# Expert retrieval: u and v rows gathered as one 8 KB row, weights and diagonals slot by slot

**Profiler page.** The page is one execution under the profiler, slowest core; times in us unless marked ns, Lnnn a source line. Parts: engine busy times, 40 slices in busy tenths (PEclk is TensorE's granted clock), DMA queues, the critical chain, the costliest instruction groups (busy, mean ns, idle before and its releaser), DMA issues. The chain is left out here.

```text
span 9253.9 us, 95340 instructions
## 1 busy us (share of the span) xinstructions
PE 7315.0 (79%) x31078; PEld 4507.4 (49%) x31078; DVE 4618.2 (50%) x10131; ACT 1801.1 (19%) x3910; POOL 3234.3 (35%) x3073
## 2 busy tenths in 40 slices
PE   6888888889867676776678888889898677666766
PEld 2777776745433222222237777777454322222322
DVE  1555544550375555555525554555304755555555
ACT  1232222210111111111112222221101111111111
POOL 0001001100027777777601100101000377777775
PEclk8999998999988888888889999999998888888888
DMA  3000000112139999999830000001111499999997
GB/s 136 16 9 9 9 9 10 30 35 60 42 107 372 349 366 352 350 363 347 317 131 9 9 9 9 13 14 30 39 52 49 171 367 349 347 357 346 368 336 283
DMA packets 627068, 1521.21 MB, mean 164 GB/s; under 512 B 56546, under 2 KB 285560, under 8 KB 626808
## 3 DMA queue, kind: packets, MB, share of 16 engines
q0 software_dynamic: 368640, 1342.34, 39.0%
q1 hardware_dynamic: 257600, 174.74, 6.2%
q10 hardware_dynamic: 568, 0.22, 0.0%
HBM read 1513.43 MB, written 3.67 MB: 164 GB/s over the span
## 5 line engine op out<-in xcount | busy, mean ns | idle before, releaser
L1793 PE MATMUL ps<-arena 128*128 128x512 f32 x5120 | 2622.3, 671 | 1118.9 <-ACT arena L1686 1116.8
L1793 PEld LDWEIGHTS ps<-arena 128*128 128x128 f32 x5120 | 1075.0, 215 | 2667.7 <-ACT arena L1686 1356.4
L1732 DVE CUSTOM_DVE_ANT_0 arena<-arena 128x1024 f32<-128x1024 f32 x1280 | 1555.5, 1227 | 1314.6 <-DMA arena<-peer_u,arena 1295.0
L424 PE MATMUL ps<-h,w 128*128 128x512 f32 x5056 | 1474.9, 452 | 310.0 <-issue 131.1
L1667 POOL DMA_INDIRECT arena<-peer_v,arena x1280 | 1437.9, 1123 | 417.9 <-issue 339.7
L1667 POOL DMA_INDIRECT arena<-peer_u,arena x1280 | 1373.8, 1073 | 514.6 <-issue 329.3
L424 PEld LDWEIGHTS ps<-h,w 128*128 128x128 f32 x5056 | 811.9, 199 | 966.4 <-issue 903.1
L690 POOL MEMSET arena<- 64x640 f32 (+1 forms) x80 | 44.7, 559 | 1853.0 <-POOLq L83 1849.4
L1764 ACT ACTIVATE arena<-arena 128x4 f32<-128x4 f32 x320 | 66.1, 207 | 2949.1 <-DVEq L1737 2949.1
L966 DVE TENSOR_TENSOR arena<-ps,level 128x512 f32<-128x512 f32 (+1 forms) x480 | 273.3, 601 | 478.6 <-PE ps L757 476.2
L763 PE MATMUL ps<-arena 128*128 128x128 f32 x3200 | 409.4, 285 | 51.9 <-DVE arena L966 51.9
(11 more groups left out here) (288 smaller groups left out, 8761.6 us busy)
## 6 DMA issues: line engine op xcount, KB each, us to landing
w<-w_in SPq DMA_DIRECT2D x132, 512.0 KB, 4.0
arena<-ada_w SPq DMA_DIRECT2D x24, 2048.0 KB, 12.2
arena<-peer_u,arena POOLq DMA_INDIRECT x1280, 6.1
arena<-peer_v,arena POOLq DMA_INDIRECT x1280, 6.2
w<-peer_wq SPq DMA_DIRECT2D x32, 512.0 KB, 6.6
w<-w_a_out SPq DMA_DIRECT2D x16, 512.0 KB, 3.6
w<-w_out SPq DMA_DIRECT2D x16, 512.0 KB, 3.8
w<-w_b_out SPq DMA_DIRECT2D x16, 256.0 KB, 2.6
```

What stands on the lines that cost most here:

```text
L424: mm = eng.matmul(psum[:, c0:c0 + n], m.w[:, slot, k, :], src[:, k, c0:c0 + n], start=(k == 0), stop=(k == KB - 1))
L1732: eng.tensor_tensor_reduce(ub[:, r, :], ub[:, r, :], hs, 1.0, 0.0, ALU.mult, ALU.add, hid[:, i:i + 1]).then_inc(u_free, 1)
L1793: mm = eng.matmul(m.bank(j), dg[:, r, :], vb[:, r, 512 * j:512 * j + 512], start=False, stop=False)
```

**Timings so far.**

| | us |
|---|---|
| median of 3 runs | 9239.96 |
| lowest and highest run | 9237.54, 9271.11 |
| profiled execution, first to last instruction | 9253.9 |
| its first retrieval, first gather issued to last add into `x` | 2717.14 to 4612.31 |
| its second retrieval | 7297.75 to 9210.29 |

**Computes.**

```python
gate = softmax(best)                              # 16 weights per head and token
u = jnp.take(u_tab, e, axis=0)                    # e: (tokens, 8, 16) expert numbers
hid = gelu(einsum('cd,chkd->chk', xc, u))         # one dot product of 1024 per slot
vsel = jnp.take(v_tab, e, axis=0)
out = einsum('chk,chkd->cd', gate * hid, vsel)    # 128 weighted rows summed per token
```

**Modification.** The host lays `peer_u` and `peer_v` side by side in one table `peer_uv`, rows of 2048 floats (8 KB), outside the timed launch. One gather per slot brings such a row into one ring `uv` of 8 buffers (as many bytes as the two rings had). A buffer is free again when PE has read its v half. GELU, the product with the gate (now ACT's, a Copy with a scale) and the diagonal are made for each slot by itself; the gates of half a group are copied in by DVE 8 slots ahead of their use. The lead of u over v and the quarter steps are gone.

```diff
-    ub, vb, dg = m.take(RING, D), m.take(RING, D), m.take(RING, P)
+    uv, dg = m.take(RING, 2 * D), m.take(RING, P)
...
+    table = d["peer_uv"].rearrange("l e c -> (l e) c")
...
+    def gather(eng, g, i):
+        off = bass.IndirectOffsetOnAxis(ap=stage.bitcast(U32)[:, i:i + 1], axis=0)
         eng.wait_ge(free, g * GROUP + (i + 1))
         eng.sem_inc(asked, 1)
+        eng.indirect_dma_start(uv[:, i % RING, :], None, table, off).then_inc(uv_in[i % RING], 16)
...
         @block.gpsimd
         def _(eng):
-            with eng.Fori(0, TILES * GROUPS_T - 1) as g:
-                for i in range(GROUP):
...
-                    gather_u(eng, g, i + LEAD)
-                    gather_v(eng, g, i)
...
+            with eng.Fori(0, TILES * GROUPS_T) as g:
+                for half in range(2):
+                    stage_rows(eng, g, half)
+                    for i in range(HALF * half, HALF * half + HALF):
+                        gather(eng, g, i)
...
         @block.vector
...
-                        if i % SUB == SUB - 1:
-                            q = i // SUB
-                            eng.wait_ge(u_free, g * GROUP + (RING + i + 1))
-                            eng.sem_inc(hid_done, 1)
-                            if q > 0:
-                                weights(eng, g, q - 1)
-                            if q % 2 == 0:
-                                select_part(ch, w, g + GROUPS_T, q // 2, shifted, exped, g + 1)
+                        wait_rows(eng, g, i)
+                        eng.tensor_tensor_reduce(uv[:, r, 0:D], uv[:, r, 0:D], hs, 1.0, 0.0, ALU.mult, ALU.add,
+                                                 hid[:, i:i + 1]).then_inc(hid_done, 1)
+                        if i == HALF // 2:
+                            load_gates(g, 1, g * GROUP + 1)
+                        if i == HALF // 2 + HALF:
+                            load_gates(g + 1, 0, g * GROUP + (HALF + 1))
+                        if i % 8 == 3:
+                            select_part(ch, w, g + GROUPS_T, i // 8, shifted, exped, g + 1)
...
         @block.scalar
+            def gelu(g, i):
+                eng.wait_ge(hid_done, g * GROUP + (i + 1))
+                eng.activation(gel[:, i:i + 1], hid[:, i:i + 1], ACT.Gelu).then_inc(gel_done, 1)
+            def weight(g, i):
+                if i % HALF == 0:
+                    eng.wait_ge(g_in, g * 2 + (i // HALF + 1))
+                eng.wait_ge(gel_done, g * GROUP + (i + 1))
+                eng.activation(wgt[:, i:i + 1], gel[:, i:i + 1], ACT.Copy, scale=g16[:, i:i + 1]).then_inc(wgt_done, 1)
+            def diag(g, i):
+                eng.wait_ge(wgt_done, g * GROUP + (i + 2))
+                eng.wait_ge(free, g * GROUP + (i + 1))
+                eng.activation(dg[:, i % RING, :], m.ident[:, :], ACT.Copy, scale=wgt[:, i:i + 1]).then_inc(dg_done, 1)
...
         @block.tensor
...
                         for j in range(2):
-                            mm = eng.matmul(m.bank(j), dg[:, r, :], vb[:, r, 512 * j:512 * j + 512], start=False, stop=False)
-                        mm.then_inc(v_free, 1)
+                            mm = eng.matmul(m.bank(j), dg[:, r, :], uv[:, r, D + 512 * j:D + 512 * j + 512],
+                                            start=False, stop=False)
+                        mm.then_inc(free, 1)
```

More of the change, by code:

```diff
@@ L116, in __init__ @@
         self.used = 0
-        self.u_in = [ctx.enter_context(nc.semaphore(f"u_landed{i}")) for i in range(RING)]
-        self.v_in = [ctx.enter_context(nc.semaphore(f"v_landed{i}")) for i in range(RING)]
+        self.uv_in = [ctx.enter_context(nc.semaphore(f"uv_landed{i}")) for i in range(RING)]
         self.qkv_in = [ctx.enter_context(nc.semaphore(f"rwkv_weights{i}")) for i in range(3)]
@@ L1631, in stage_retrieve @@
     s = st.sem
-    SUB = 4
-    QS = GROUP // SUB
-    LEAD = 4
     HALF = GROUP // 2
-    u_in, v_in = m.u_in, m.v_in
+    uv_in = m.uv_in
     before = l * (16 * TILES * SLOTS // RING)
-    u_free, v_free, hid_done, gel_done, w_done, dg_done, staged, g_in = (
-        s(n) for n in ("u_free", "v_free", "hid_done", "gelu_done", "weights_done", "diag_done", "staged", "gates_in"))
+    free, hid_done, gel_done, wgt_done, dg_done, staged, g_in = (
+        s(n) for n in ("row_free", "hid_done", "gelu_done", "weight_done", "diag_done", "staged", "gates_in"))
     dve, pair, shifted, exped, selected = (s(n) for n in ("dve", "pair", "shifted", "exponentials", "selected"))
@@ L1661, in stage_rows, with wait_rows @@
         eng.wait_ge(staged, g * 2 + (half + 1))
-    def gather(eng, g, i, free, table, buf, landed):
-        off = bass.IndirectOffsetOnAxis(ap=stage.bitcast(U32)[:, i % GROUP:i % GROUP + 1], axis=0)
+    def gather(eng, g, i):
+        off = bass.IndirectOffsetOnAxis(ap=stage.bitcast(U32)[:, i:i + 1], axis=0)
         eng.wait_ge(free, g * GROUP + (i + 1))
         eng.sem_inc(asked, 1)
[L1667 to L1686, removed]
+        eng.indirect_dma_start(uv[:, i % RING, :], None, table, off).then_inc(uv_in[i % RING], 16)
+    def wait_rows(eng, g, i):
+        eng.wait_ge(uv_in[i % RING], before + g * (16 * (GROUP // RING)) + 16 * (i // RING + 1))
     with nc.Block() as block:
@@ L1690, in _, with load_gates @@
         def _(eng):
-            stage_rows(eng, 0, 0)
-            for i in range(LEAD):
-                gather_u(eng, 0, i)
-            with eng.Fori(0, TILES * GROUPS_T - 1) as g:
-                for i in range(GROUP):
[L1696 to L1699, removed]
-                    gather_u(eng, g, i + LEAD)
-                    gather_v(eng, g, i)
[L1702 to L1708, removed]
+            with eng.Fori(0, TILES * GROUPS_T) as g:
[3 more added lines that the diff above has]
+                        gather(eng, g, i)
         @block.vector
         def _(eng):
+            def load_gates(g, half, n):
+                a = HALF * half
+                eng.wait_ge(wgt_done, n)
+                eng.tensor_copy(g16[:, a:a + HALF], w.gate[:, bass.ds(g * GROUP + a, HALF)]).then_inc(g_in, 1)
             eng.sem_inc(selected, GROUPS_T)
-            eng.sem_inc(u_free, RING)
             eng.sem_inc(x_out, 1)
             eng.memset(zero, 0.0).then_inc(zeroed, 1)
+            eng.tensor_copy(g16[:, 0:HALF], w.gate[:, 0:HALF]).then_inc(g_in, 1)
             with eng.Fori(0, TILES) as t:
@@ L1757, in _ @@
         def _(eng):
+            def gelu(g, i):
[10 more added lines that the diff above has]
+                eng.activation(dg[:, i % RING, :], m.ident[:, :], ACT.Copy, scale=wgt[:, i:i + 1]).then_inc(dg_done, 1)
+            eng.sem_inc(wgt_done, 1)
             with eng.Fori(0, TILES) as t:
@@ L1760, in _ @@
                     g = t * GROUPS_T + tg
[L1761 to L1767, removed]
+                    for i in range(GROUP):
+                        gelu(g, i)
+                        weight(g, i)
+                        diag(g, i)
+                        if i == 19:
                             eng.wait_ge(shifted, g + 1)
                             eng.activation(w.ex, w.ex, ACT.Exp).then_inc(exped, 1)
-                    diag(eng, g, QS - 1)
                 eng.wait_ge(summed, t + 1)
@@ L1780, in _ @@
             eng.wait_ge(zeroed, 1)
-            eng.sem_inc(v_free, RING)
+            eng.sem_inc(free, RING)
             with eng.Fori(0, TILES) as t:
@@ L1789, in _ @@
                         r = i % RING
-                        eng.wait_ge(v_in[r], before + g * (16 * (GROUP // RING)) + 16 * (i // RING + 1))
+                        wait_rows(eng, g, i)
                         eng.wait_ge(dg_done, g * GROUP + (i + 1))
                         for j in range(2):
-                            mm = eng.matmul(m.bank(j), dg[:, r, :], vb[:, r, 512 * j:512 * j + 512], start=False, stop=False)
-                        mm.then_inc(v_free, 1)
+                            mm = eng.matmul(m.bank(j), dg[:, r, :], uv[:, r, D + 512 * j:D + 512 * j + 512],
+                                            start=False, stop=False)
+                        mm.then_inc(free, 1)
                 for i in range(2):
@@ L1835 @@
     arrays, dram = {}, {}
+    inputs = dict(inputs)
+    inputs["peer_uv"] = np.concatenate([np.asarray(inputs.pop("peer_u")), np.asarray(inputs.pop("peer_v"))], axis=-1)
     for name, value in inputs.items():
```

9 lines of the change are left out of this document (removed).

**Estimate beforehand.** POOL's descriptor writing, locked out by VectorE's dots, was taken as the bound. Per layer 5.7 + 1629.5 + 16 + 4.2 + 6.8 = 1662 us gave a span of 8771, less 13.9, stated as 8755; range 8640 to 9000.

**After the run.** The kernel now needs 5.7% less time.

The changed kernel takes 8724.9 us (median of 4 runs, 8722.1 to 8729.9); the kernel before took 9248.6 beside it. The ratio is 0.943, 95% interval 0.941 to 0.944. The profiled execution has a span of 8728.2 us, 525.7 less than before.

A forecast was written before the change was run, and what follows sets the result against it.

The forecast's parts named there:

- POOL flat out before, locked out by the dot: Retrieval, kernel before: POOL cannot write descriptors during a dot with two SBUF operands; 1735 of 1895 us, 2.71 per slot.
- A gather's time goes by rows: POOL's gather: 128 rows as now, so one 8 KB-row gather takes 0.94 us plus any wait for a dot.
- The rival of POOL by bytes: POOL's gather: an 8 KB row becomes two descriptors, 2 x 0.937 us; about 9010 us in all; chance 12%.
- A slot costs the transfer, 2.43 to 2.62, taken 2.55: Inside a tile: DMA queues never empty, so the 8 KB-row transfer sets each slot's time in us; chance 73%.
- The clock rival: TensorE: short batches hold it at 1.2 GHz and it sets the pace, about 9950 us; chance 6%, shared with slow packets.
- Tile ends, 4 us: Between tiles: engines stand still 13.5 + 3.2 - 13.0 = 3.7 us, taken 4, four times per layer; bounds 0 and about 9.
- Start 5.7 us: Start of a retrieval: from the first gather to its dot, 4.43 us before, about 5.7 with twice the bytes.
- End: End of a retrieval: 4.2 us from the last dot to its release, then 6.8 to the last add.
- Sum for a layer: One retrieval: 5.7 + 639 x 2.55 + 16 + 4.2 + 6.8 = 1662 us, against 1895.2 and 1912.5 before.
- Weights and diagonals by slot cost nothing: ACT, DVE and PE inside a tile: ACT at most 1.5 us per slot, each with room under 2.55.
- the 9.9 us against 20.4: Ring of 8: a buffer held 4.2 + 5.7 us, from gather to release, against 8 x 2.55 us around the ring.
- The signs named: Trace: slots of 2.5 to 2.6 us, over 400 GB/s, POOL share under 0.6, 0.94 us rows, packets 0.31 to 0.33 us.

The follow-up runs named there:

- the halved dot: Each dot taken over 512 of the 1024 columns: in the kernel before 8966.8 us, in the kernel after 8705.8 us.
- the memsets: The kernel after with one or three 128 x 512 memsets on GpSimd ahead of each gather, each waited for: 8780.7 and 10371.4 us.
- the halved bytes: The kernel after with each gather bringing 128 rows of 4 KB, not 8 KB, and TensorE reading the dot's half: 7889.5 us.
- fours: The kernel after with GELU and weights made four slots at a time again, diagonals still slot by slot: 9159.1 us.
- pairs: The kernel after with GELU and weights made two slots at a time: 8749.7 us.
- the three-memset run: The kernel after with three 128 x 512 memsets on GpSimd ahead of each gather, one after the other: 10371.4 us.

**Why the prediction was right, step by step.**

- *POOL flat out before, locked out by the dot.* Right, by the halved dot, which gave 290 us before and 19 after, and by the memsets, which bring back a POOL-bound kernel with the new transfers. The gather of the earlier trace rows was read a little wrong: it is 1.66 - 0.94 = 0.72 us longer, not 0.8, and ends 0.80 us after the dot.
- *A gather's time goes by rows.* Right: 8 KB rows take 0.932 us at the least, where 4 KB rows took 0.933 in the earlier trace rows. The rival of POOL by bytes needed 1.87.
- *A slot costs the transfer, 2.43 to 2.62, taken 2.55.* Right in kind, by the halved bytes; it is 2.485. The rate of the plain load in the earlier trace rows, 423 GB/s, was the better one to take than the gathers' own stretch of 18 us: 639 x 0.065 = 42 us a layer.
- *The clock rival.* Its sign was wrong: in the steady rhythm, with 0.5 us of idle after each short batch, the granted clock is 1.00, and the retrieval's mean of 0.94 lies above the 0.86 of the longer batches with 4 us between.
- *Tile ends, 4 us.* Mis-sized: a group with a tile's end takes 92.5 to 94 us and the one behind it 73 to 74, so 93 + 73.7 - 2 x 79.5 is 7 to 8. The sum there was 13.5 from release to next release, 3.2 of latency, less 13.0 of queued transfers, 3.7 in all. The rows give 3066.86 - 3051.99 = 14.9 for the first, about 2 for the second (the bytes flow again at about 3068.9) and 9.9 for the third (they run out at about 3061.9), 7.0 in all. So the queue was the term taken too full, by 3 us: POOL had already waited 6.43 us shortly before (3045.79), behind a selection part. And from the next dot to the next asking it takes 6.9 us where 4.2 stood, with TensorE's granted clock at 0.55 at that point.
- *Start 5.7 us.* 2726.35 - 2720.58 = 5.77. *End:* from the last dot to the last add's end 4359.54 - 4346.20 = 13.3, taken 11.
- *Sum for a layer:* 5.8 + 639 x 2.535 (the mean slot, tile ends in it) + 13.3 = 1639, taken 1662. The slots were taken 42 too dear, the tile ends some 15 too cheap and the end 2. The two layers lie 44 us under the sum, as the span lies 43 under the predicted 8771. Part of the closeness is luck: over two layers the slots were some 84 us too dear and the ends some 33 too cheap, and the 13.9 us taken off from span to median are 3.3 here.
- *Weights and diagonals by slot cost nothing.* True as a cost, but the prediction did not see what hangs on it: with fours the merged gather gives 92 us, not 524. In the 9.9 us against 20.4 the work by slot stood in the 4.2 us, and nothing was worked out for the ring without it. Neither part does it alone (9105 and 9159 us); pairs would have been nearly as good. The chain up to the release was right: in the rhythm above it is 3096.54 to 3098.82 + 1.99 = 3100.81, 4.27 us, taken 4.2. But the next asking comes 6.1 us after the dot, since POOL asks in order, stands behind dots and meets a selection part now and then; that step was put at nothing.
- *The signs named.* Slot, rate, POOL's share, its shortest row and the mean packet came as said. "POOL idle until 'PE ps' before nearly each gather" did not: it holds for 556 of 1280, and 667 show "issue", since a gather that stands still for a dot takes up POOL's free time. With the halved dot it is 1101 of 1280.

**What to carry to other kernels.**

Look at the engine that issues the transfers before believing a high DMA share (here 0.94 at 342 GB/s, 0.85 at 291 and 1.01 at 422). A shorter instruction on a third engine can show by one run who really sets the pace. When two buffers are merged into one, work out the time a buffer is held, from asking to release with the transfers of its neighbours in it, against ring length times slot; below that a delay cost little here (25 us with pairs), above it the round set the slot (434 us with fours). After the main bound is moved, the stops at loop ends are next, and giving the waiting engine the next tile's work removes them.

**What was not expected of the hardware.**

- TensorE's granted clock is 1.00 from 3096 to 3104 us, in batches of four matmuls with 0.5 us of idle between. It is 0.55 from 3062 to 3068, behind 5.38 us of idle at a tile's end, and over the whole retrieval 0.94, where before with idles of 4 us it was 0.86.
- A gather that begins 0.11 us into a dot takes 1.92 us in the steady rhythm above and ends 0.80 us after the dot: of its 0.94 us only about 0.14 are done before it must stop.
- A wait on a memset by the gather behind it on the same engine costs 0.68 us, on the next memset 0.15 (the three-memset run).
- What stays open: why the work by slot alone moves dots and gathers apart in the kernel before, and the size of a packet by itself. The kernel after with one gather that writes each 8 KB row as two pieces of 4 KB (`e4_split_rows`) gave no result. Counted in the two traces from 3000 to 3018 us, the median packet takes 0.159 us at 4 KB and 0.312 at 8 KB, so, by an estimate from these numbers, two small packets in place of a large one cost 8 x (0.318 - 0.312) = 0.05 us a slot, some 60 us of the 524; by the means, 0.163 and 0.314, it is twice that.
